# Attention scores taken two row tiles at a time, in two breaks of a head instead of four

## What was changed

TensorE takes the scores of row tiles 2 and 3 in stage 1 and those of row tiles 0 and 1 in stage 5, the first of each pair into banks 6 and 7 and the second into banks 4 and 5. The transposes that shared a break with scores get breaks in stages 2, 3, 6 and 7, and VectorE's and ScalarE's lists are put in the new order. Three joints change who waits for whom: a pair needs bank 7 as well, the transposes of stages 2 and 6 wait until `biased` has read bank 6 and bank 7, and the second softmax of stage 6 comes ahead of the evacuation of banks 0 to 3 in stage 7.

```diff
--- before.py
+++ after.py
@@ -942,9 +942,14 @@
                     after(act, og_done, it - 3)
                     nc.scalar.copy(o_chan[:, :], bank[7][:, :]).then_inc(o_copied, 1)
                 if s == 1 and has(2):
-                    probs_hi(it - 2, 1)
                     exps(it - 2, 2, two)
                 if s == 2:
+                    if has(3):
+                        act.wait_ge(o_back, it - 2)
+                        nc.scalar.activation(o_chan[:, :], bank[7][:, :], ACT.Square).then_inc(o_sqd, 1)
+                    if has(2):
+                        probs_hi(it - 2, 1)
+                        exps(it - 2, 3, two)
                     if has(1):
                         act.wait_ge(qkvz_in, it * NC)
                         after(act, pv_done, it - 2)
@@ -952,12 +957,8 @@
                         after(act, gate_done, it - 1)
                         nc.scalar.activation(ztan[:, :, :], qkvz[:, :, 3 * SEG:4 * SEG], ACT.Tanh, scale=0.5)\
                             .then_inc(ztan_done, 1)
-                    if has(3):
-                        act.wait_ge(o_back, it - 2)
-                        nc.scalar.activation(o_chan[:, :], bank[7][:, :], ACT.Square).then_inc(o_sqd, 1)
                 if s == 3 and has(2):
                     probs_hi(it - 2, 2)
-                    exps(it - 2, 3, two)
                 if s == 4 and has(1):
                     for j in range(2):
                         act.wait_ge(tqk_done, (it - 1) * 2 + j + 1)
@@ -967,7 +968,9 @@
                                 .then_inc(qk_hi, 1)
                         else:
                             nc.scalar.copy(qT_hi[:, 1, :], bank[5][:, :]).then_inc(qk_hi, 1)
-                if s == 5:
+                if s == 5 and has(1):
+                    exps(it - 1, 0, one)
+                if s == 6:
                     if has(3):
                         act.wait_ge(ot_done, it - 2)
                         nc.scalar.activation(oT_hi_flat[:, ds((it - 3) * L, L)], bank[7][:, :], ACT.Copy,
@@ -975,7 +978,7 @@
                     if has(2):
                         probs_hi(it - 2, 3)
                     if has(1):
-                        exps(it - 1, 0, one)
+                        exps(it - 1, 1, one)
                 if s == 7:
                     if has(0):
 
@@ -992,7 +995,6 @@
                             nc.scalar.activation(qkvz[:, c, :], bank[c][:, :], ACT.Copy,
                                                  scale=small[:, 36 + c:37 + c]).then_inc(qkvz_in, 1)
                     if has(1):
-                        exps(it - 1, 1, one)
                         probs_hi(it - 1, 0)
 
             def head_iteration(m, half, it=None):
@@ -1369,7 +1371,7 @@
             own(V.tensor_scalar(stat[:, 63:64], stat[:, 62:63], -1.0, -LAM_INIT, ALU.mult, ALU.add))
             neg_lam = stat[:, 63:64]
 
-            def biased(hd, q, par_):
+            def biased(hd, q, par_, first_bank=4):
 
 
                 w = wbias[:, par_, :]
@@ -1380,7 +1382,7 @@
                 V.memset(stat[:, 34:35], 0.0)
                 for j in range(2):
                     ins = V.tensor_tensor_reduce(
-                        out=sbias[:, j, :], in0=bank[4 + j][:, :], in1=w, scale=1.0,
+                        out=sbias[:, j, :], in0=bank[first_bank + j][:, :], in1=w, scale=1.0,
                         scalar=-3.0e38, op0=ALU.add, op1=ALU.max, accum_out=stat[:, 32 + j:33 + j])
                 own(ins)
                 V.tensor_scalar(stat[:, 36:38], stat[:, 32:34], -1.0, None, ALU.mult).then_inc(smax, 1)
@@ -1410,21 +1412,19 @@
                     V.tensor_scalar(stat[:, 0:16], stat[:, 64:80], 1.0 / HD, EPS, ALU.mult, ALU.add)\
                         .then_inc(qk_ms, 1)
                 if s == 1 and has(2):
-                    biased(it - 2, 2, two)
-                    probs_lo(it - 2, 1)
+                    biased(it - 2, 2, two, 6)
                 if s == 2:
+                    if has(2):
+                        combine(it - 2, 2, two)
+                        probs_lo(it - 2, 1)
+                        biased(it - 2, 3, two)
                     if has(1):
                         qk = qkvz[:, :, 0:2 * SEG].rearrange("p c (s n) -> p c s n", n=HD)
                         dve.wait_ge(qk_rs, it)
                         dve.wait_ge(qkvz_in, it * NC)
                         V.tensor_tensor(qk, qk, stat[:, 16:32].rearrange("p (c s) -> p c s", c=NC)
                                         .unsqueeze(3).to_broadcast([P, NC, 4, HD]), ALU.mult).then_inc(qk_ready, 1)
-                    if has(2):
-                        combine(it - 2, 2, two)
                 if s == 3:
-                    if has(2):
-                        biased(it - 2, 3, two)
-                        probs_lo(it - 2, 2)
                     if has(3):
                         total = stat[:, SUM0 + one * NC:SUM0 + (one + 1) * NC]
                         V.scalar_tensor_tensor(stat[:, 88:92], total, EPS, total, ALU.mult, ALU.mult)
@@ -1432,9 +1432,10 @@
                         own(V.reduce_sum(stat[:, 56:60], o_sq[:, :, :], axis=AXX))
                         V.scalar_tensor_tensor(stat[:, 48:52], stat[:, 56:60], 1.0 / SEG, stat[:, 88:92],
                                                ALU.mult, ALU.add).then_inc(o_ms, 1)
+                    if has(2):
+                        probs_lo(it - 2, 2)
+                        combine(it - 2, 3, two)
                 if s == 4:
-                    if has(2):
-                        combine(it - 2, 3, two)
                     if has(1):
                         for j in range(2):
                             dve.wait_ge(qk_hi, (it - 1) * 2 + j + 1)
@@ -1453,9 +1454,14 @@
                                                          stat[:, 52 + c:53 + c], gate[:, one, c, :],
                                                          ALU.mult, ALU.mult)
                         ins.then_inc(og_done, 1)
-                if s == 5:
+                if s == 5 and has(1):
+                    biased(it - 1, 0, one, 6)
+                    dve.wait_ge(ztan_done, it)
+                    V.scalar_tensor_tensor(gate[:, one, :, :], ztan[:, :, :], 1.0, qkvz[:, :, 3 * SEG:4 * SEG],
+                                           ALU.add, ALU.mult).then_inc(gate_done, 1)
+                if s == 6:
                     if has(1):
-                        biased(it - 1, 0, one)
+                        combine(it - 1, 0, one)
                     if has(3):
                         dve.wait_ge(ot_hi, it - 2)
                         V.scalar_tensor_tensor(oT_lo_flat[:, ds((it - 3) * L, L)], bank[7][:, :], chan[:, 2:3],
@@ -1463,13 +1469,9 @@
                                                ALU.mult, ALU.subtract).then_inc(ot_lo, 1)
                     if has(2):
                         probs_lo(it - 2, 3)
-                if s == 6 and has(1):
-                    dve.wait_ge(ztan_done, it)
-                    V.scalar_tensor_tensor(gate[:, one, :, :], ztan[:, :, :], 1.0, qkvz[:, :, 3 * SEG:4 * SEG],
-                                           ALU.add, ALU.mult).then_inc(gate_done, 1)
-                    combine(it - 1, 0, one)
+                    if has(1):
+                        biased(it - 1, 1, one)
                 if s == 7 and has(1):
-                    biased(it - 1, 1, one)
                     combine(it - 1, 1, one)
                     probs_lo(it - 1, 0)
 
@@ -1911,6 +1913,23 @@
                     product(bank[4 + j][:, :], a, (qT_hi[rs, 1, :], qT_lo[rs, 1, :]), True, True)\
                         .then_inc(s_done, 1)
 
+            def score_pair(hd, q):
+                pe.wait_ge(qk_lo, hd * 2 + 2)
+                if q == 0:
+                    after(pe, at_lo, (hd - 1) * NC + 3)
+                    after(pe, og_done, hd - 1)
+                    after(pe, smax, hd * NC)
+                else:
+                    pe.wait_ge(at_lo, hd * NC + 1)
+                    after(pe, o_copied, hd)
+                    pe.wait_ge(smax, hd * NC + 2)
+                for i, first_bank in enumerate((6, 4)):
+                    for j in range(2):
+                        rs = slice(j * HD, (j + 1) * HD)
+                        cols = slice((q + i) * P, (q + i + 1) * P)
+                        product(bank[first_bank + j][:, :], (qT_hi[rs, 0, cols], qT_lo[rs, 0, cols]),
+                                (qT_hi[rs, 1, :], qT_lo[rs, 1, :]), True, True).then_inc(s_done, 1)
+
             def probs_t(hd, q):
                 pe.wait_ge(a_done, hd * NC + q + 1)
                 after(pe, at_lo, hd * NC + q)
@@ -1951,32 +1970,30 @@
 
             def stage_ops(m, half, s, has):
                 it = m * 2 + 2 + half
-                if s == 1:
-                    if has(2):
-                        scores(it - 2, 2)
+                if s == 1 and has(2):
+                    score_pair(it - 2, 2)
+                if s == 2 and has(2):
+                    pe.wait_ge(smax, (it - 2) * NC + 3)
```

(17 more changed lines are left out.)

## What the kernel has to compute

```python
q = rmsnorm(q.reshape(b, l, ATTN_HEADS, 2, ATTN_HEAD_DIM), q_norm) * (ATTN_HEAD_DIM ** -0.5)
k = rmsnorm(k.reshape(b, l, ATTN_HEADS, 2, ATTN_HEAD_DIM), k_norm)
...
def block(args):                     # one block of 128 queries
    ...
    s = jnp.einsum('bqhtd,bkhtd->bhtqk', qb, k).astype(jnp.float32) + bias[None, :, None]
    pr = jax.nn.softmax(s, axis=-1)
    attn = pr[:, :, 0] - lam * pr[:, :, 1]
    return jnp.einsum('bhqk,bkhe->bqhe', attn.astype(v.dtype), v)
...
o = rmsnorm(o, subln) * (1.0 - lam_init)
o = o.reshape(b, l, ATTN_V_DIM) * jax.nn.silu(z)
return o @ w_out
```

## The kernel as it stood

| | before |
|---|---|
| time, median of 3 | 764.84 us |
| profiled execution, its own time | 764.98 us |
| its span | 763.2 us |
| TensorE busy | 751.6 us (98%) |
| VectorE, ScalarE, GpSimd busy | 479.7, 412.4, 453.3 us |
| granted TensorE clock, mean | 1.0 |
| chain that ended last, TensorE's share | 88% |
| biased, one map (L1382, mean) | 687 ns |
| exps, one map (L928, mean) | 719 ns |
| high part of a weight unit on ScalarE (L693, mean) | 1049 ns |

### Its profile

One profiled execution on the slowest core, in us unless ns is written; L12 is line 12 of the kernel. 1 busy time (PEld: TensorE's weight loads), 2 busy tenths in 40 slices (PEclk: granted clock), 3 DMA queues, 4 the chain that ended last, 5 costly groups with the idle time before them and its releaser, 6 DMA issues.

```text
span 763.2 us, 11694 instructions
## 1 busy us (share of the span) xinstructions
PE 751.6 (98%) x3876; PEld 613.9 (80%) x3876; DVE 479.7 (63%) x889; ACT 412.4 (54%) x823; POOL 453.3 (59%) x263
## 2 busy tenths in 40 slices
PE   7999999999999999999999999999999999999998
PEld 6888888888888888888878888877777777777776
DVE  4777768575858677686951111465657566666756
ACT  7665664738284655749432245256556555555641
POOL 7474876758495767756854335764654646555261
PEclk9999999999999999999999999999999999999999
DMA  8367465544626264544623224313222131230002
GB/s 249 89 223 173 159 151 179 140 166 120 211 74 184 100 165 165 139 167 112 236 69 116 84 82 133 109 55 108 79 75 89 55 101 55 86 106 27 28 1 111
DMA packets 100197, 91.11 MB, mean 119 GB/s; under 512 B 5456, under 2 KB 87728, under 8 KB 97080
## 3 DMA queue, kind: packets, MB, share of 16 engines
q1 hardware_dynamic: 95936, 67.25, 29.8%
q10 hardware_dynamic: 4088, 23.24, 9.8%
q0 software_dynamic: 128, 0.05, 0.0%
HBM read 88.13 MB, written 2.39 MB: 119 GB/s over the span
## 4 chain that ended last, share of the span: by engine, by line
PE 88%; DVE 4%; issue 4%; ACT 2%; POOL 2%; DVEq 0%; ACTq 0%; POOLq 0%
PE bank L1606 72%; PE bank L1781 3%; PE bank L1753 2%; PE bank L1766 2%; PE bank L1918 2%; PE bank L1948 1%; PE bank L1725 1%; POOL stat L517 1%; PE bank L1738 1%; PE bank L1616 1%; PE bank L1940 1%; PE bank L1627 1%; DVE am L1395 1%; PE bank L1934 0%; PE bank L1834 0%
## 5 line engine op out<-in xcount | busy, mean ns | idle before, releaser
L526 POOL TENSOR_TENSOR w_lo<-w_raw,w_hi 128x1024 fp32r<-128x1024 f32 x104 | 256.2, 2467 | 217.4 <-ACT w_hi L693 211.8
L1606 PE MATMUL bank<-hn_hi,w_hi 128*128 128x512 f32 x376 | 150.2, 399 | 0.0
L1606 PE MATMUL bank<-hn_hi,w_lo 128*128 128x512 f32 x376 | 146.9, 391 | 0.0
L693 ACT CAST w_hi<-w_raw 128x1024 fp32r<-128x1024 f32 x104 | 108.9, 1049 | 70.1 <-PE bank L1606 65.8
L1606 PE MATMUL bank<-hn_lo,w_hi 128*128 128x512 f32 x376 | 146.4, 389 | 0.0
L1606 PE MATMUL bank<-w_hi,hn_hi 128*128 128x512 f32 x316 | 126.9, 402 | 0.5 <-DVE hn_lo L1266 0.5
L1606 PE MATMUL bank<-w_hi,hn_lo 128*128 128x512 f32 x316 | 123.6, 391 | 0.0
L1606 PE MATMUL bank<-w_lo,hn_hi 128*128 128x512 f32 x316 | 123.0, 389 | 0.0
L1148 DVE SCALAR_TENSOR_TENSOR c_acc<-bank,par,c_acc 128x510 f32<-128x510 f32 (+1 forms) x128 | 95.9, 749 | 27.3 <-ACT c_acc L743 18.5
L1606 PEld LDWEIGHTS bank<-hn_hi,w_lo 128*128 128x128 f32 x376 | 70.6, 188 | 15.2
L1606 PEld LDWEIGHTS bank<-hn_lo,w_hi 128*128 128x128 f32 x376 | 70.7, 188 | 14.1
(11 more groups left out here) (254 smaller groups left out, 1282.8 us busy)
## 6 DMA issues: line engine op xcount, KB each, us to landing
w_raw<-in_ssd_w_in SPq DMA_DIRECT2D x48, 512.0 KB, 4.3
w_raw<-in_attn_w_in SPq DMA_DIRECT2D x64, 256.0 KB, 3.1
rows<-acs_rows ACTq DMA_DIRECT2D x14, 1024.0 KB, 5.6
edec<-exp_rows ACTq DMA_DIRECT2D x16, 512.0 KB, 6.2
w_raw<-in_ssd_w_out SPq DMA_DIRECT2D x16, 512.0 KB, 3.6
w_raw<-in_attn_w_out SPq DMA_DIRECT2D x16, 256.0 KB, 3.1
wbias<-bias_rows SPq DMA_DIRECT2D x8, 448.0 KB, 4.2
rows<-in_x SPq DMA_DIRECT2D x4, 512.0 KB, 5.2
```

The costliest lines, as they stand in the source:

```text
L526: nc.gpsimd.tensor_tensor(w_lo[:, s, :], w_raw[:, s, :], f32(w_hi[:, s, :]), ALU.subtract)\
L693: nc.scalar.copy(w_hi[:, s, :], w_raw[:, s, :]).then_inc(hi_done, 1)
L1606: ins = T.matmul(dst, a[i], b[j], start=first and n == 0, stop=last and n == 2)
```

## Forecast, written ahead of the run

TensorE, busy 98% of the span, was taken to bound the kernel: 764.84 us less 3.2 saved plus 3.5 of waiting gives 765.1; stated as 764.7 us, no change, between 761.4 and 767.6.

## On the chip

The edit cost 0.9% of the run time.

The changed kernel takes 772.16 us (median) against 764.81 us, a ratio of 1.009 (95% interval 1.0076 to 1.0104): slower, by 7.3 us. The profiled execution of it took 770.44 us at a mean granted clock of 1.000 and two timed ones 772.10 and 772.23 us at 0.998 and 0.997, so the trace shows 5.4 us of the loss (span 768.6 us against 763.2).

What follows compares the result with a forecast made beforehand.

Steps and rivals of the forecast that it cites:

- saving and wait nearly cancel: Whole kernel: 3.2 us saved on TensorE's breaks against 3.5 us of new waiting, so no change; chance of same 0.40.
- VectorE's tail: VectorE's difference, two key/query remainders and gated product, 4.2 us; forecast to end some 0.7 us after TensorE reaches the pair.
- The way to a slower kernel that the prediction named: VectorE's tail 1.4 us late instead of 0.7, the pair waiting 7 us in all: 768.6 us; chance of slower 0.24.
- Two long score breaks save 0.5 us a head: TensorE's breaks: fewer switches into and out of scores, 0.5 us a head over six to seven heads, 3.2 us.
- 10.54 and 10.04 us of breaks a head: TensorE's breaks in one head: 10.54 us before, 10.04 us estimated with two long score breaks and separate transposes.
- The first pair waits 0.7 us for the gated product in five iterations: First score pair needs bank 7, held until VectorE's gated product reads it: some 0.7 us in five iterations, 3.5 us.
- The other new waits (the evacuation of banks 0 to 3 after the second softmax, bank 6 before the transposes) have 0.6 us or more to spare: TensorE's waits for banks 0 to 3 and bank 6: claimed 0.6 us or more to spare, nothing added to the time.

## Looking back

### Why the prediction was wrong

**The outcome.** The prediction said no change, 764.7 us in a range up to 767.6; the kernel took 772.16 us, 7.3 us more than before. The main cause is where the pipeline of heads fills and empties. There TensorE waits 2.20 and 1.38 us for banks 0 to 3, whose evacuation the change put behind the second softmax on ScalarE, and 1.60 us for a key remainder (the low part of the transposed keys). These three are 5.2 us; the profiled span grew by 5.4. In the full iterations, saving and wait nearly cancel as forecast: a head takes 32.65 us for 32.51. With only the evacuation put back ahead of the softmax the kernel took 768.34 us, 3.8 us less (2.4 us less in the profiled span; the rest is the clock of the timed executions). With only VectorE's tail earlier (ScalarE's copy of the third row tile and the gated product moved ahead), which takes away the wait of 1.60 us and a third of the five waits of the full iterations, it took 768.40 us (2.8 us less in the span). With both it took 765.45 us. The way to a slower kernel that the prediction named, a tail 1.4 us late and 7 us of waits, did not happen: the tail came 0.72 us late.

**"Two long score breaks save 0.5 us a head": right, and too small.** With all three groups of waits moved out of the way (evacuation first, VectorE's tail earlier, GpSimd's low part of the values later) a head took 31.84 us and had no wait in it, against 32.51 us before, which had none either. The saving is 0.67 us a head, and that kernel took 762.36 us, 0.997 of the time before (0.9957 to 0.9982). Only this difference was measured; no row shown adds up to the 10.54 and 10.04 us of breaks a head from which the 0.5 us was taken. In the kernel as changed TensorE's waits in the heads grew from 0.6 to 9.5 us and the span by 5.4, so some 3.5 us were saved there (an estimate) for the 3.2 forecast. So the idea of the change is sound; the order of work around it is what cost. The two row tiles follow each other at 0.23 us, and the step from the dense products into the scores and out again costs 0.32 to 0.34 us instead of 0.23 at two starts on the way in and two on the way out, now twice a head instead of four times. The Trainium skill says in "TensorEngine Tiling (Array Packing)", under Key Properties, that changing the tiling mode drains TensorE; the trace agrees, with about 0.1 us more at each such start. The drain need not be all of it: the second dense product behind a break of transposes starts late as well (578.62 to 578.94, 0.32 us), and there both sides have 128 rows.

**"The first pair waits 0.7 us for the gated product in five iterations": right.** Five waits of 0.72 to 0.76 us, 3.6 us in all for the 3.5 forecast, and by the chain that was named: ScalarE copies the third row tile's transposed difference (584.21) only behind the last softmax, the values' high part and the gate's tanh, and then VectorE's tail, with the low part of that copy, runs from 584.80 to 588.96, 4.2 us as forecast.

**"The other new waits (the evacuation of banks 0 to 3 after the second softmax, bank 6 before the transposes) have 0.6 us or more to spare": this step failed, at the evacuation.** It holds for an iteration with all its heads. There TensorE has transposes in stage 6 and twelve products of values in stage 7 before it comes back to bank 0, and the evacuation, although late, is in time: no such wait stands in heads 2 to 6. In the first iteration with a softmax there is no older head, hence neither transposes nor values; TensorE comes to bank 0 right behind the one transposed difference at 499.67, and ScalarE begins the evacuation only at 501.66, after the two halves of the softmax: 2.20 us. Some 0.85 us of these came from GpSimd: the tiny step of VectorE that the softmax waits for took 1.02 us instead of 0.17, ending at 500.20 with GpSimd's low part of a weight unit (500.17). This share is an estimate from the length of the step, as no run moved that weight unit. With the evacuation put back ahead of the softmax the step was just as slow, and the wait fell to 0.43 us. Behind the loop the next product asks for all four evacuations at once: 1.38 us. An iteration that lacks a head takes work away from TensorE faster than from the chain that it waits for.

**The wait of 1.60 us was not in the sum at all.** In the second iteration VectorE's difference took 2.84 us instead of 0.75, from 520.18, while GpSimd formed the low part of a weight unit from 520.07 to 522.47:

```profile
520.18 2.84 DVE L1397 SCALAR_TENSOR_TENSOR am<-ex,stat 128x512 f32<-128x512 f32 x1
...
520.07 2.40 POOL L526 TENSOR_TENSOR w_lo<-w_raw,w_hi 128x1024 fp32r<-128x1024 f32 x1 [0.66 <-ACT w_hi L693]
```

In the kernel before this difference ran from 518.32 in 0.75 us; with ScalarE's copy of the third row tile coming later it runs into the weight unit. Behind it in VectorE's list, before and after, stand the key remainders that the scores wait for. The kernel before was held up like this once too, at the difference of another row tile (2.38 us from 512.34), and there TensorE waited 0.38 us. With VectorE's tail earlier this wait went; but then the difference met GpSimd's low part of the values in every full iteration, took 1.76 us, and five waits of 0.49 us stood where those of 0.72 us had been. With the low part of the values moved behind the weight unit the difference took 0.75 us throughout, these five waits went, and the time fell from 765.45 to 762.36 us. Each wait that is taken away alone uncovers the next, and only the last step made the kernel faster than before.

**What stays open.** Of the 7.3 us, 1.7 us are the distance of two timed executions (0.998 and 0.997 of the granted clock) from the profiled one (1.000). Executions at 0.998 or less came only in kernels with waits in every full head: two of three with the change as it is, one of four with the evacuation put back, two of four with VectorE's tail earlier, three of ten with both, none of six with all waits of the full heads gone and none of the kernel before. They take some 1.0 to 1.9 us longer than the others of the same kernel. No trace caught one, so where in the kernel the clock falls was not seen; that the idle time of TensorE brings it about is only argued. Behind the last head about 1.7 us of waiting for one difference remain even in the fastest variant: the chain of norms behind the last evacuation does not get shorter when TensorE does. GpSimd has a share in that too, some 1.06 us by the same kind of estimate: the tiny step of VectorE in front of the softmax took 1.23 us instead of 0.17 in the fastest variant.

```profile
700.92 1.23 DVE L1386 TENSOR_SCALAR stat<-stat 128x2 f32<-128x2 f32 x1
...
699.73 2.40 POOL L526 TENSOR_TENSOR w_lo<-w_raw,w_hi 128x1024 fp32r<-128x1024 f32 x1 [1.34 <-DVE qkvz L1524]
```

### What to carry to other kernels

Reckon a reordering of a software pipeline three times: for a full iteration, for the first ones that lack older stages, and for what comes behind the loop; in this kernel the full iteration was right to 0.2 us and the ends cost 5 us. When a release that the busiest engine needs (an evacuation) and work that nobody waits for yet stand in one engine's list, the release goes first. And a waiting chain on VectorE is to be read together with GpSimd's timeline: a step there has two prices, even a tiny one.

### What the runs showed of the hardware

- An operation of VectorE with two inputs in the on-chip memory that starts while GpSimd forms such a low part is held up nearly to its end: the 128x512 difference took 0.75 us alone, 1.76 us beside the low part of the values and 2.84 us beside the low part of a weight unit, and ended 0.55 us after GpSimd's operation both times. Where the difference started first (585.91 with the change, 0.75 us), it was GpSimd's weight unit that took longer, 2.85 us from 586.07 instead of 2.40. Beside GpSimd's root of four numbers a row (585.09 to 586.09) the same difference kept its 0.75 us. The gated product, which reads one input from a bank, took 1.12 us beside a weight unit (581.16) and 1.12 us with GpSimd idle (710.31 in the kernel before). The Trainium skill states in "GPSIMD Engine Reference", Specifications, that the two engines share interfaces, with contention for VectorE instructions that have two inputs there or run in a mode with two ports; the trace agrees, and shows that nearly the whole of the overlap is lost, not a share of it.
- Two inputs are not needed for it: a step with one input of two numbers a row took 1.02 us (499.18) and 1.23 us (700.92) instead of 0.17, and ended 0.02 to 0.03 us after GpSimd's weight unit.
- Scores of 64 rows run side by side in pairs although the program issues three products of one half and then three of the other: twelve matmuls started at six times, 573.38 to 574.64, the two of a pair 0.01 us apart.
